# The gate product of one token tile moved from the routing chain to behind the first expert product

## What was changed

The two jobs of the per-layer term for the first tile and the first column half, ("pl", 0, 0) and ("pg", 0, 0), leave the routing chain. There the 2 matmuls of "pl" stood ahead of the transposes of the second tile, the first 4 matmuls of "pg" between the router and the ranks, and the last 4 between the counts and the gather. Now all ten stand together behind G of the first quad, ahead of the pair of the second tile that is there already. The sigmoid on ScalarE and the product on VectorE move with them, and the jobs get other PSUM banks.

```diff
--- before.py
+++ after.py
@@ -171,8 +171,8 @@
 
 MIX_JOBS = [(("wo", 0, 2), 0), (("wo", 1, 2), 1), (("wo", 0, 0), 2), (("wo", 1, 0), 3), (("t1", 2, 0), 4), (("t1", 2, 1), 5),
             (("wo", 0, 1), 6), (("rt", 2), 7), (("t1", 0, 0), 0), (("t1", 0, 1), 1), (("rt", 0), 3), (("wo", 1, 1), 2),
-            (("pl", 0, 2), 4), (("pg", 0, 2), 5), (("pl", 0, 0), 0), (("t1", 1, 0), 6), (("t1", 1, 1), 7), (("rt", 1), 1),
-            (("rk", 0), 3), (("rk", 1), 6), (("rk", 2), 7), (("cnt",), 1), (("pg", 0, 0), 2),
+            (("pl", 0, 2), 4), (("pg", 0, 2), 5), (("t1", 1, 0), 6), (("t1", 1, 1), 7), (("rt", 1), 1),
+            (("rk", 0), 3), (("rk", 1), 6), (("rk", 2), 7), (("cnt",), 1),
             (("X0", 0), 3), (("X0", 1), 6), (("ST0",), 7)]
 
 
@@ -192,7 +192,7 @@
 
     tokens = [(("X", 0), 2), (("X", 1), 3)] if g < QUADS - 1 else []
     combine = [(job, b) for job, b in zip(COMBINE_JOBS, (7, 0, 1, 2, 3))]
-    j = [(("G",), 0)] + plain(0, 1, 2, 3) + [(("U",), 1)] + plain(1, 0, 7, 0)
+    j = [(("G",), 0)] + plain(0, 0, 4, 5) + plain(0, 1, 2, 3) + [(("U",), 1)] + plain(1, 0, 7, 0)
     if g:
         j += tokens
     j += [(("hT",), 4), (("Y", 0), 5), (("Y", 1), 6)] + plain(1, 1, 1, 2) + plain(1, 2, 3, 4) + combine
@@ -1176,11 +1176,8 @@
                 for t in range(3):
                     job_read(pe, (layer, "pT", t))
                 plain(0, 2)
-                plain_low(0, 0)
                 turn_mixed(1)
                 router(1)
-                half_gate = lambda h: project_half(layer, ("pg", 0), 0, xT, [("pg", 0, 0), ("pg", 0, 1)], h)
-                half_gate(0)
 
                 pe.wait_ge(route_out, 3 * (layer + 1))
                 for t in range(3):
@@ -1192,7 +1189,6 @@
                 for t in range(3):
                     ins = mm(b[0:1, 0:32], ones[0:NT[t], 0:1], route[0:NT[t], t, :], t == 0, t == 2)
                 done(ins)
-                half_gate(1)
 
                 def combine_sample(b):
 
@@ -1245,6 +1241,7 @@
 
                     first_layer("G", 0)
                     if g == 0:
+                        plain(0, 0)
                         plain(0, 1)
                     first_layer("U", 1)
                     if g == 0:
@@ -1602,7 +1599,6 @@
                     act.activation(r[:, 18:22], rl[0:n, t, 0:4], ACT.Exp, bias=r[:, 17:18], accum_out=r[:, 22:23])
                     act.activation(r[:, 43:44], r[:, 25:26], ACT.Exp, bias=r[:, 42:43]).then_inc(route_v, 1)
                 plain_gate(0, 2)
-                plain_gate(0, 0)
 
                 def read_tokens(key):
                     job_done(act, key)
@@ -1619,6 +1615,7 @@
                     job_done(act, key)
                     emptied(act.activation(eh[:, :], bank(key)[:, :], ACT.Silu), key)
                     if g == 0:
+                        plain_gate(0, 0)
                         plain_gate(0, 1)
                         plain_gate(1, 0)
                     elif g < QUADS - 1:
@@ -2067,7 +2064,6 @@
                     emptied(dve.tensor_copy(xeT[:, 4:8, :], bank(key)[:, :].rearrange("p (c t) -> p c t", c=4)), key)
 
                 gated(0, 2)
-                gated(0, 0)
                 read_tokens((layer, "X0", 1))
                 job_done(dve, (layer, "ST0"))
                 for g in range(QUADS):
@@ -2079,6 +2075,7 @@
                         dve.wait_ge(sel_out, QUADS * layer + g + 2)
                         weigh(quad).then_inc(selw_out, 1)
                     if g == 0:
+                        gated(0, 0)
                         gated(0, 1)
                     job_read(dve, (layer, "moe", g, "G"))
                     key = (layer, "moe", g, "U")
```

## The computation

```python
def trunk_layer(x, ple, pos, lp, lb, cache):
    ...
    x = layernorm(DN_ALPHA * x + merged @ lp['w_out'], lp['ln1_g'], lp['ln1_b'])
    moe_out = hier_moe(x, lp['w_rg'], lp['w_re'], lp['w1'], lp['w3'], lp['w2'])
    ple_term = jax.nn.sigmoid(x @ lp['w_ple_gate']) * (ple @ lp['w_ple'])
    x = layernorm(DN_ALPHA * x + moe_out + ple_term, lp['ln2_g'], lp['ln2_b'])
    ...

def hier_moe(x, w_rg, w_re, w1, w3, w2):
    ...
    g_prob = jax.nn.softmax((xt @ w_rg).astype(jnp.float32), axis=-1)
    g_top, g_idx = lax.top_k(g_prob, 1)
    e_logits = (xt @ w_re).astype(jnp.float32).reshape(T, N_GROUPS, EXPERTS_PER_GROUP)
    ...
    e_top, e_idx = lax.top_k(jax.nn.softmax(e_logits, axis=-1), TOP_K)
    ...

def expert_block(args):
    xb, e = args
    h = jax.nn.silu(xb @ w1[e]) * (xb @ w3[e])
    return h @ w2[e]
```

## Baseline

| | |
|---|---|
| median of 3 runs | 1799.9 us (1798.9 to 1801.02) |
| profiled execution | 1801.73 us, its span 1799.9 us |
| mean granted TensorE clock | 0.905 of full speed |
| TensorE busy (matmul) | 1457.7 us, 81% of the span |
| VectorE, ScalarE busy | 453.9 us (25%), 267.7 us (15%) |
| DMA read from HBM | 486.69 MB |

### Its profile

One profiled execution on the slowest core, in us unless ns is written; L12 is line 12 of the kernel. 1 busy time (PEld: TensorE's weight loads), 2 busy tenths in 40 slices (PEclk: granted clock), 3 DMA queues, 4 the chain that ended last, 5 costly groups with the idle time before them and its releaser, 6 DMA issues.

```text
span 1799.9 us, 21058 instructions
## 1 busy us (share of the span) xinstructions
PE 1457.7 (81%) x8984; PEld 728.8 (40%) x8985; DVE 453.9 (25%) x1009; ACT 267.7 (15%) x649; POOL 49.7 (3%) x95
## 2 busy tenths in 40 slices
PE   5999789999987657765697998799999777677753
PEld 3555554454433213321253565545544332133311
DVE  3232562153111011100313416512422110111003
ACT  1332321111100000000134323111111000000001
POOL 1200000000000000000021000000000000000000
PEclk9999998999999888878798998799999998899786
DMA  8302213494999999999741033036759999999992
GB/s 293 116 9 94 100 53 105 144 378 197 424 427 426 426 427 427 426 427 426 296 153 64 1 105 129 13 130 228 286 237 425 426 427 427 426 426 427 426 427 109
DMA packets 97458, 491.04 MB, mean 273 GB/s; under 512 B 9264, under 2 KB 15184, under 8 KB 47696
## 3 DMA queue, kind: packets, MB, share of 16 engines
q1 hardware_dynamic: 92608, 478.16, 65.1%
q0 software_dynamic: 4752, 11.45, 1.9%
HBM read 486.69 MB, written 2.89 MB: 272 GB/s over the span
## 4 chain that ended last, share of the span: by engine, by line
PE 54%; DMA 31%; DVE 5%; SPq 4%; issue 3%; ACT 2%; DVEq 0%; POOL 0%; ACTq 0%
PE bank L811 51%; DMA arena<-in_w_e_up 7%; DMA cst<-in_w_e_gate 5%; SPq L670 4%; DMA arena<-in_w_e_gate 3%; DMA lb<-in_w_e_up 3%; DMA lb<-in_w_e_down 3%; PE bank L849 2%; DMA xT<-in_w_e_gate 2%; DMA xT<-in_w_e_up 1%; DMA cst<-in_w_e_up 1%; DMA arena<-in_w_e_down 1%; DMA lb<-in_w_e_gate 1%; DMA cst<-in_w_e_down 1%; DVE arena L1854 1%
## 5 line engine op out<-in xcount | busy, mean ns | idle before, releaser
L811 PE MATMUL bank<-arena 128*32 128x512 f32 (+11 forms) x2648 | 549.3, 542 | 106.0 <-issue 36.0
L811 PE MATMUL bank<-ring,arena 128*32 128x512 f32 (+4 forms) x1720 | 446.7, 614 | 166.9 <-DMA arena<-in_w_e_up 42.5
L811 PE MATMUL bank<-ring,xT 128*32 128x128 f32 (+5 forms) x2496 | 457.2, 399 | 7.7 <-issue 3.2
L811 PEld LDWEIGHTS bank<-arena 128*32 128x32 f32 (+5 forms) x2648 | 216.4, 151 | 254.9 <-issue 245.5
L811 PEld LDWEIGHTS bank<-ring,xT 128*32 128x32 f32 (+1 forms) x2496 | 223.2, 144 | 219.2 <-issue 200.7
L811 PEld LDWEIGHTS bank<-ring,arena 128*32 128x32 f32 (+1 forms) x1720 | 132.8, 132 | 436.5 <-issue 422.5
L811 PE MATMUL bank<-arena,x_sb 128*128 128x128 f32 (+1 forms) x768 | 135.9, 307 | 0.6 <-DVE arena L2105 0.6
L811 PE MATMUL bank<-cst,arena 128*32 128x512 f32 (+2 forms) x240 | 122.0, 647 | 0.7 <-issue 0.7
L811 PEld LDWEIGHTS bank<-arena,x_sb 128*128 128x128 f32 (+1 forms) x768 | 104.3, 187 | 41.5 <-issue 12.5
L811 PE MATMUL bank<-lb,arena 128*32 128x512 f32 x160 | 89.2, 710 | 0.0
L2086 DVE TENSOR_TENSOR arena<-arena,bank 128x512 f32<-128x512 f32 x16 | 11.0, 688 | 273.4 <-PE bank L811 273.4
(11 more groups left out here) (221 smaller groups left out, 836.0 us busy)
## 6 DMA issues: line engine op xcount, KB each, us to landing
arena<-in_w_e_gate SPq DMA_DIRECT2D x64, 1024.0 KB, 26.2
arena<-in_w_e_up SPq DMA_DIRECT2D x60, 1024.0 KB, 26.3
arena<-in_w_e_down SPq DMA_DIRECT2D x58, 1024.0 KB, 26.5
ring<-in_w_e_down SPq DMA_DIRECT2D x52, 1024.0 KB, 26.4
ring<-in_w_e_up SPq DMA_DIRECT2D x48, 1024.0 KB, 26.8
ring<-in_w_e_gate SPq DMA_DIRECT2D x44, 1024.0 KB, 26.3
ring<-in_w_in SPq DMA_DIRECT2D x32, 1024.0 KB, 9.1
ring<-in_w_out SPq DMA_DIRECT2D x8, 1024.0 KB, 5.2
```

The source lines that it names most:

```text
L811: return pe.matmul(out, lhsT, rhs, start=first, stop=last, skip_group_check=True)
```

## Timing with the edit

Slower: a run takes 0.8% more time than it did.

| | before | changed |
|---|---|---|
| median | 1800.46 us (4 runs) | 1814.55 us (4 runs, 1813.63 to 1816.16) |
| ratio to before | | 1.008, 95% interval 1.0063 to 1.0098 |
| span of the profiled execution | 1799.9 us | 1814.4 us |
| mean granted TensorE clock | 0.905 | 0.896 |

The change costs 14 us, 0.8%.

What follows compares the result with a forecast made beforehand. The weight stream was taken to set the end. Per layer G starts 1.0 us earlier and a hole adds 1.3 us: +0.3 us, +0.6 us for both, forecast 1800.5 us, between 1794.5 and 1805.0 us.

Steps and rivals of the forecast that it cites:

- What bounds the layer: The layer moves with the weight stream's resumption, when the first half of G frees slots (429.40 us), plus any hole.
- The price of the lower clock: Router and first half of the gather: TensorE idles in the chain and runs at 1.2 GHz; 2.9 us taken back.
- The gain of the shorter chain: Router to gather without the removed products: choice ready at about 412.4 us, gather could start 3.9 us earlier.
- The hole in the weight stream behind the first groups of pieces: Added block behind G delays the next issue to 450.3 us, its data to 452.0 us: a hole of about 1.3 us.
- The stream stays filled later on: Later TensorE work comes 7.7 us later; stream still filled when the second quad frees slots, slack about 1.5 us.
- The other side that I named: Clock stays up through the shorter chain: G 3.9 us earlier, two layers gain 5.2 us, 1794.7 us; chance 0.16.

## Review

### Why the prediction was wrong, point by point

The change took ten matmuls out of the chain that leads from the router to the gather of the first quad's tokens and put them behind the first expert product G. I had forecast 1800.5 us, no change, with 1805.0 us as the upper end; the kernel took 1814.55 us beside 1800.46 us.

**Main cause.** The matmuls were what had TensorE's clock up again by the time of the gather. Without them the engine pauses 2.74, 3.44 and 0.77 us in the chain, the granted clock is 0.50 (1.2 GHz) from 404 to 434 us in layer 0, and the gather takes 15.06 instead of 8.41 us in each layer. The weight stream, which sets the end of a layer, resumes only when the first half of G is done, so both layers are longer by it: 6.69 and 5.49 us up to that resumption, of 14.5 us in all. A further 1.10 and 1.18 us come from the hole that the moved block makes in the stream. Putting matmuls of the same size back in the same places, their result thrown away, and leaving the moved ones behind G, gave 1796.17 us with a gather of 8.40 us (1798.79 us for the kernel before on the same chip). Cutting the moved block from ten matmuls to two while the chain stayed bare gave 1811.06 us with a gather of 15.06 us and no hole.

- **What bounds the layer: right.** I had said that the layer moves with the moment at which the stream resumes. That moved by 7.64 us in layer 0, and the last landing by 8.74 us.
- **The price of the lower clock: this step failed.** I did see that the pauses would drop the clock, and took back 2.9 us for the router and the first half of the gather, which supposes that the clock comes back within the gather. In the kernel before it had been at 0.56 from 406 to 408 us and at 1.00 from 410 us on, but that return had come during eight wide matmul instructions in one piece (406.20 to 411.58 us), the very work that the change removes. In the changed kernel the clock stayed at 0.50 through the ranks, all 15 us of the gather and the first part of G. In layer 0, against the kernel before: transposes, router and their hand-over to VectorE 2.2 us longer (VectorE starts on the router's result at 409.58 instead of 406.43 us, the whole chain being 0.95 us late there), the gather 6.65 us longer, the first half of G about 1.1 us longer. Beside the gain of 3.9 us that I had set against it, the lower clock cost, by an estimate, 10.6 us in layer 0 (3.9 + 6.69), not 2.9 us. The term was too small even for what it named: the router alone came out 1.64 us longer (3.60 for 1.96 us), and half of what the gather lost is 3.3 us.
- **The gain of the shorter chain: wrong in size, and as a consequence.** I had the gather start 3.9 us earlier before the clock's price. It started 1.02 us earlier, measured from the transposes. The choice of experts was ready 1.5 us later than before, not 1.4 us earlier, since VectorE got the router's result later and the ranks ran at the lower level too. One reading was off by a little: the ranks began 1.65 us after the routes were out (411.42 and 409.77 us), where I had taken 1.4 us.
- **The hole in the weight stream behind the first groups of pieces: right.** Forecast about 1.3 us a layer, measured 1.0 us in the window from 458 to 460 us; from the resumption to the last landing the stream took 1.10 us more in layer 0 and 1.18 us more in layer 1. With the moved block cut to two matmuls that excess was gone (443.57 and 443.67 us for 443.79 and 443.46 us before).
- **The stream stays filled later on: right.** The second quad's first pieces are issued 16.2 us later than before (510.41 for 494.19 us), and apart from the hole the DMA share in the windows of 4 us stays at 0.99 or more until 528 us.
- **The other side that I named, faster because the clock stays up: wrong way.** The same quantity decided it, but it went to the lower level for longer, not less. The range had no room for a gather that runs at 1.2 GHz from end to end.

The Trainium skill has the mechanism on its page "TensorE: Matmul & The Clock Gate": the section "What's actually happening" says that the array's clock is gated by how busy TensorE has been lately, and the section "Loop structure matters more than you think" that matmuls with a long wait between them run cold, at the lower level. This case's trace agrees for the fall, with 0.50 behind pauses of 2.74 and 3.44 us; here the waits are for the steps of VectorE in a serial chain. For the return the trace shows that being busy was not enough by itself: the gather ran for 15.06 us without a pause at 0.50.

What stays open is why the gather did not bring the clock back itself. With twelve narrow matmuls between the counts and the gather the clock was at 0.50 until 420 us and at 0.94 from 420 to 422 us, where the gather begins; the gather's own 48 instructions, narrow too, left it low for 15 us. Two things differ in the rows: a pause of 0.77 us stands ahead of the gather in the changed kernel and none ahead of the twelve, and an instruction of the gather took 0.31 us and one of the twelve 0.23 us at the same level. Two more differ in the program: the gather multiplies by the selection matrix, which is nearly all zeros, where the twelve multiplied by a triangle of ones, and a third of its matmuls read the 32 rows of the last tile only. No run tells these apart. The gather does not stop a return that is under way: with two wide matmuls directly ahead of it the clock was at 0.50 until 419 us and at 1.00 from 420 us, inside a gather that had begun at 417.51 us.

### What to carry to other kernels

Matmuls that stand in the waits of a serial chain do not only use idle time, they can keep TensorE's clock up for the critical work behind them; before such filler is moved out of a chain, read the granted clock in the windows of that chain and ask what follows at the lower level. Price the lower level for all the critical work behind the pauses, up to the next stretch where the kernel before shows the clock coming back, and do not count a return that was earned by the work that is moved. If the filler has to go, other work in its place does: twelve narrow matmuls in one of the places brought the kernel from 1.008 (1.0063 to 1.0098) of the time before to 1.0017 (1.0006 to 1.0029).

### What the runs showed of the hardware that I had not expected

- TensorE without a pause in its timeline for the 15.06 us of the gather stayed at a granted clock of 0.50, and this in both layers; the clock came back only within the first half of G (0.50 until 434 us, 0.87 from 434 to 436 us in layer 0).
- With part of the filler the outcome can differ from run to run of one program: with four wide matmuls behind the router alone 1796.1 to 1808.9 us, with two ahead of the gather 1800.8 to 1810.1 us, each in two separate groups; with twelve narrow ones ahead of the gather only 1800.7 to 1803.1 us. The kernel before ran from 1793.3 to 1802.5 us on one of the chips, so not all of such a spread is the filler's.
- A stretch that no edit touches, from the last landing of layer 0 to the transposes of layer 1, took 414.1 to 421.6 us over the eight kernels' profiles, at a granted clock of 0.91 to 0.93. Differences of two or three microseconds between kernels of this kind are not to be explained from one profile each.
